# Moving two units' housekeeping ahead of the operand split of the grouped-attention branch

**Profile.** How to read it: one execution, slowest core, us unless ns; L and a number is a source line. 1 busy time by engine, 2 the same in 40 slices (tenths; PEclk the granted TensorE clock), 3 DMA queues, 4 the chain that set the end, 5 groups by cost and what they waited for, 6 DMA issues and landing times.

```text
span 2463.2 us, 42028 instructions
## 1 busy us (share of the span) xinstructions
PE 2239.6 (91%) x17181; PEld 2073.1 (84%) x17181; DVE 1674.6 (68%) x2073; ACT 1008.5 (41%) x1189; POOL 231.5 (9%) x202
## 2 busy tenths in 40 slices
PE   7788899799999889999999698999999969899998
PEld 5556688799999778999999577889999967788998
DVE  8999545455468967665478877665557887766554
ACT  3110534443344455444344265444344425544432
POOL 3675000200000010000000011000000001100000
PEclk9899899899999999999999799999999988999999
DMA  7565576366555423546555223345555432234652
GB/s 229 198 227 190 184 257 236 113 223 210 201 167 171 138 91 115 171 155 203 188 163 171 86 74 98 126 152 187 198 158 163 154 103 69 86 120 137 204 183 75
DMA packets 290342, 392.59 MB, mean 159 GB/s; under 512 B 8503, under 2 KB 256653, under 8 KB 283534
## 3 DMA queue, kind: packets, MB, share of 16 engines
q1 hardware_dynamic: 285620, 383.53, 47.7%
q10 hardware_dynamic: 3482, 5.79, 0.7%
q0 software_dynamic: 1088, 1.10, 0.2%
HBM read 387.14 MB, written 3.15 MB: 158 GB/s over the span
## 4 chain that ended last, share of the span: by engine, by line
PE 71%; DVE 18%; POOL 3%; ACT 3%; issue 3%; DMA 1%; DVEq 0%; SPq 0%; ACTq 0%; POOLq 0%
PE L L847 59%; PE M L847 4%; DVE w_rest L430 3%; PE M L988 2%; DVE work L2470 1%; DVE m L1952 1%; DVE n_rest L1961 1%; PE M L1329 1%; POOL work_r L825 1%; DVE m L2264 1%; DVE work L2575 1%; DVE rstd L1949 1%; DVE work L2447 1%; PE M L1104 1%; POOL dup L804 1%
## 5 line engine op out<-in xcount | busy, mean ns | idle before, releaser
L847 PE MATMUL L<-n_high,w_high 128*128 128x256 f32 x3424 | 981.6, 287 | 33.4 <-DVE w_rest L430 14.2
L847 PE MATMUL L<-n_high,w_rest 128*128 128x256 f32 x3424 | 963.7, 281 | 0.0
L847 PE MATMUL L<-n_rest,w_high 128*128 128x256 f32 x3424 | 963.6, 281 | 0.0
L430 DVE TENSOR_TENSOR w_rest<-raw,w_high 128x2048 fp32r<-128x2048 f32 x293 | 671.8, 2295 | 258.3 <-PE L L847 250.6
L424 ACT ACTIVATE w_high<-raw 128x2048 fp32r<-128x2048 f32 x293 | 560.9, 1915 | 399.5 <-PE L L847 348.4
L847 PEld LDWEIGHTS L<-n_high,w_high 128*128 128x128 f32 x3424 | 657.4, 192 | 78.2 <-issue 60.4
L847 PEld LDWEIGHTS L<-n_rest,w_high 128*128 128x128 f32 x3424 | 657.4, 192 | 0.4
L847 PEld LDWEIGHTS L<-n_high,w_rest 128*128 128x128 f32 x3424 | 657.7, 192 | 0.0
L847 PE MATMUL L<-hid_high,w_high 128*128 (+1 forms) x704 | 197.0, 280 | 5.9 <-DVE hid_rest L2372 5.9
L847 PE MATMUL L<-hid_rest,w_high 128*128 (+1 forms) x704 | 195.9, 278 | 0.0
L847 PE MATMUL L<-hid_high,w_rest 128*128 (+1 forms) x704 | 195.8, 278 | 0.0
(11 more groups left out here) (391 smaller groups left out, 2898.4 us busy)
## 6 DMA issues: line engine op xcount, KB each, us to landing
raw<-in_w_in SPq DMA_DIRECT2D x116, 1024.0 KB, 5.5
raw<-in_w_ffn SPq DMA_DIRECT2D x99, 1024.0 KB, 5.2
raw<-in_w_ada SPq DMA_DIRECT2D x24, 1024.0 KB, 5.8
work<-in_w_ada SPq DMA_DIRECT2D x16, 1024.0 KB, 7.4
raw<-in_w_out SPq DMA_DIRECT2D x16, 1024.0 KB, 5.2
raw<-in_w_gate SPq DMA_DIRECT2D x11, 1024.0 KB, 7.0
raw<-in_w_up SPq DMA_DIRECT2D x11, 1024.0 KB, 5.4
raw<-in_w_down SPq DMA_DIRECT2D x11, 1024.0 KB, 5.0
```

What stands on the lines that cost most here:

```text
L430: nc.vector.tensor_tensor(w_rest[:, u.first % 2, :], raw[:, u.first % 4, :], w_high[:, u.first % 4, :].bitcast(F32), ALU.subtract).then_in ...
L847: ins = mm(dst, a, b, start=first and i == 0, stop=last and i == 2, skip_group_check=skip)
```

**Old kernel.**

| | before |
|---|---|
| time, median of 3 runs | 2462.73 us (2459.56 to 2465.11) |
| the profiled execution's own time | 2465.11 us |
| its span in the profile | 2463.2 us |
| TensorE busy (matmul) | 2239.6 us, 91% |
| VectorE busy | 1674.6 us, 68% |
| ScalarE busy | 1008.5 us, 41% |
| mean granted TensorE clock | 0.955 of full |
| chain that ended last, by engine | PE 71%, DVE 18%, POOL 3%, ACT 3%, issue 3%, DMA 1% |

**Task.**

```python
y_gqa = gqa_merge(o_gqa) @ lp["w_gqa"]          # branch 2, "proj2"
y_diff = diff_merge(o_diff, lp["diff_norm"], lam_init) @ lp["w_diff"]
gates = jax.nn.sigmoid(zgate.reshape(b, l, N_BRANCH, D_MODEL))   # "gate0" .. "gate3"
ys = jnp.stack([y_four, y_conv, y_gqa, y_diff], axis=2)
return jnp.sum(gates * ys, axis=2) @ lp["w_out"]
```

**Patch.** On both ScalarE and VectorE the two calls of `unit_ended` for the units 2 and 3 of `gate2` are put before the split of `og` instead of after it. TensorE's program is unchanged, and so is every operation's size.

```diff
@@ ScalarE
                 attention(p + "gqa", {0: lambda: head_square(3), 3: head_roots, 6: heads_high})
+                unit_ended(p + "gate2", 2)
+                unit_ended(p + "gate2", 3)
                 act.wait_ge(o_ready, NHEADS[p + "gqa"])
                 multiplied(act, p + "proj3")
                 A(b_high[:, :, :], og, ACT.Copy).then_inc(z_ready, 1)
-                unit_ended(p + "gate2", 2)
-                unit_ended(p + "gate2", 3)
                 unit_ended(p + "proj2", 0)
                 unit_ended(p + "proj2", 1, more=False)
```

**Estimate beforehand.** The prediction took TensorE to bound the stage from gate2's last unit into proj2. Its terms were 2462.7 + 14.1 (three pauses of 4.7 us) + 4 (slow clock) = 2481 us, range 2474 to 2488 us.

**Effect.** Change in run time: +0.74%.

| | before | after |
|---|---|---|
| time, median | 2464.54 us (7 runs, 2459.56 to 2476.90) | 2487.68 us (7 runs, 2476.71 to 2494.31) |
| ratio after : before | | 1.0074 (95% interval 1.0049 to 1.0098) |
| span of the profiled execution | 2463.2 us | 2490.9 us |
| mean granted TensorE clock | 0.955 | 0.953 |

The change made the kernel slower: 0.0074 of 2464.54 us is 18.2 us, with an interval from 12 to 24 us; the two medians alone lie 23.1 us apart, inside it. One execution of the kernel before, timed beside the experiments, ran at a granted clock of 0.553 and took 3719.92 us; it is in no ratio. No engine got more work: the same 42028 instructions ran, and TensorE's order is the same.

The account below looks back on a forecast made before the run.

Parts of the forecast that it names:

- TensorE bounds the stage: From gate2's last unit into proj2: TensorE runs on without a pause at 1009.83 before the change.
- nothing was late there which the change could bring forward: At proj2's start: b_high was written at 999.85 and b_rest at 1001.80, both behind gate2's units.
- a serial chain of tanh, weight copy, `b_high` and `b_rest`: Between gate2's unit 3 and proj2: 0.50, about 1.9, about 1.06 and 1.22 us, together 4.7; three passes give 14.1 us.
- VectorE's own new order adds nothing: During the pause before proj2: VectorE's own rest split ends meanwhile and adds nothing.
- no slack behind takes the pause back: Behind proj2: the merge and the 3.5 us wait for w_out's operand move along as a whole.
- The clock, put at about 1.5 us behind each pause and 4 us in all: Behind each 4.7 us pause: a slow-clock spell of about 1.5 us on average, partly overlapping the next pause; 4 us in all.

**Why the prediction was right.**

The prediction was 2481 us, with a range of 2474 to 2488 us. The median was 2487.7 us, 0.3 us inside the upper end; the ratio of 1.0074 puts the time at 2464.5 + 18.2 = 2482.7 us.

The main cause: in the changed kernel ScalarE may write `b_high` only after it has dealt with gate2's unit 3, and that waits until TensorE has done this unit. TensorE's next unit, the first of proj2, needs `b_high` and `b_rest` at that very moment. So it stands still while tanh, weight copy, `b_high` and `b_rest` run one after the other: three pauses of 4.7 us, one in each pass through the mixer, 14.2 us of the 18.2. With only unit 2 moved ahead the wait for the last unit is not there, and the kernel took as long as before (ratio 0.9991, 0.9965 to 1.0016).

- That TensorE bounds the stage and nothing was late there which the change could bring forward: right. Before, proj2 began without a pause, and no stage got faster by the new order.
- That the pause is a serial chain of tanh, weight copy, `b_high` and `b_rest`, 4.7 us long: right in each link. The chain after shows 0.50 us from the start of the tanh to the weight copy, then 1.90, 0.95 and 1.24 us. The Trainium skill, "TensorE: Matmul & The Clock Gate", section "Architectural detail: the array is 16× 32×32, not 1× 128×128", calls the queues of ScalarE and VectorE strictly first in, first out; the trace agrees, as VectorE stood 11.57 us at one wait, with two weight splits behind it whose units TensorE had finished, when ScalarE's order alone was changed.
- That VectorE's own new order adds nothing: right for the change as a whole, where VectorE's weight split has ended and VectorE waits another 1.07 us for `b_high`. It is not harmless, though: with VectorE's order alone changed TensorE paused 3 x 3.6 us (ratio 1.0066). The two halves overlap, so their losses do not add; and taking back VectorE's half alone made it worse (pauses of 7.0 us, ratio 1.0127), because its weight splits then queue behind the late `b_high`.
- That no slack behind takes the pause back: right. TensorE's next wait, for the operand of `w_out`, stayed at 10.6 us in three places.
- The clock, put at about 1.5 us behind each pause and 4 us in all (three times 1.5 is 4.5): the net was near, the parts were not, so the near hit of this term is luck. Behind each pause TensorE fell to 1.2 GHz, and from the last unit of gate2 to proj2's first merge the three passes lost 2.0, 1.9 and 2.6 us more than the pauses, 6.5 us in all. In the third pass the slow spell that used to follow the next wait did not come, which gave 2.6 us back; the net is 3.9 us. With the pause filled by matmuls of constants the clock stayed at 1.00, and these stretches lost 15.5 us instead of 20.7, pauses included, so 5.2 of the 6.5 us go with the clock. The Trainium skill, on the same page under "What's actually happening", says that TensorE's clock falls to half after idling and that activity brings it back; the traces agree (0.50 behind an empty pause, 1.00 behind a filled one).

What stays open: the time shows the loss but not its parts, as its interval is 12 us wide. So it is no proof of the parts that the changed places, with the 2.6 us given back, come to 18.1 us and the ratio to 18.2. The two profiled executions differ by another 9.6 us outside these places, which the prediction knew nothing of. The two feed-forward loops behind the second and third pass hold 4.5 and 6.0 us (the kernel after is 11.2 us late before the first of them and 15.6 behind it, 19.5 and 25.5 us at the second); what is left elsewhere comes to 0.9 us the other way. In the one profile that there is of each kernel, the loop behind the second pass was slow in all five kernels whose proj2 starts late and in neither of the two where it does not. Whether the change brings that on, or it comes and goes between executions, no run here settles.

**What to carry to other kernels.**

Before moving work ahead of the producer of an operand, look at what that work waits for: on an engine that takes its program in order, an instruction that waits for the consumer's last unit turns everything behind it into a pause of the consumer, here 4.7 us in each pass. Work whose wait ends early enough could be moved without loss: with one unit moved, the operand was ready 0.57 us before TensorE wanted it. When two engines were both reordered, do not take back one of them unmeasured, since here one half taken back alone cost more than the whole (ratio 1.0127 against 1.0074).

**What the runs showed of the hardware that was not expected.**

In the feed-forward loops TensorE has two paces at the full granted clock. The form rows of its matmuls in the loop behind the third pass, x1 (engine, operation, count, ns min/median/max, first and last start), first of the kernel before, then of the kernel after:

```profile
L847 PE MATMUL L<-n_high,w_rest x118: 276/276/276, 2299.9 to 2339.7; 128*128 128x256 f32 x118
```

```profile
L847 PE MATMUL L<-n_high,w_rest x114: 281/281/281, 2319.9 to 2359.8; 128*128 128x256 f32 x114
```

PEclk is 1.00 in both stretches, yet a weight unit takes 5.65 us instead of 5.44, and one of every three weight loads 192 ns instead of 188. Of the products that have `n_high` as operand in the loops behind c0, x0 and x1, the kernel before and the one with only unit 2 moved had none at the slower pace; the changed kernel and the one with ScalarE's order alone had those of x0 and x1, the one with VectorE's order alone those of c0 and x0, and both kernels with constants in the pause that of x0. The slower pace does not need the change, though: the products with `hid_high` that end the loop behind x1 ran at 281 ns in the kernel before, too (2400 to 2430 us). Twenty units at the slower pace are 4.3 us, about as much as the net cost of the clock above (3.9 us).
